# One more gate/up pair of each second-block FFN computed by the seven-product scheme, with its operand order rearranged

### What is the reference?

```python
D_MODEL, SEQ, D_FF, FFN_RESIDUAL, DEPTH = 1024, 512, 2816, 0.5, 2

def swiglu_2(h, w_gu, w_down):
    g, u = jnp.split(h @ w_gu, 2, axis=-1)
    return (jax.nn.silu(g) * u) @ w_down

    for l in range(DEPTH):
        mod = jnp.split(c_act @ w_ada[l] + b_ada[l], N_MOD, axis=-1)
        h = modulate(rms_norm_2(x, ffn1_norm[l]), mod[0], mod[1])
        x = x + FFN_RESIDUAL * (1 + mod[2])[:, None, :] * swiglu_2(h, ffn1_w_gu[l], ffn1_w_down[l])
        ...
        h = modulate(rms_norm_2(x, ffn2_norm[l]), mod[6], mod[7])
        x = x + FFN_RESIDUAL * (1 + mod[8])[:, None, :] * swiglu_2(h, ffn2_w_gu[l], ffn2_w_down[l])
    return rms_norm_2(x, final_norm)
```

### What was edited?

The plain pairs become three instead of four, so 19 pairs take the seven products, and the first of the six parts of hidden columns has three instead of four (the second to fourth have four each). `A22` now stands in the slot of `A11` instead of `S4`; the group (`S2`, `S4`) is made before (`A11`, `S1`), and PE's first product waits for both. The token sums stand ahead of the first plain pair on DVE and ACT, and loads, copies and subtractions of a frame are reordered. After the last frame the squares for the next norm are made by DVE (`squares`: a multiplication and an addition) instead of ACT (the square) and DVE (the addition).

```diff
@@ -31,15 +31,15 @@
 KT = D // P
 FT = 22
 PARTS = ((0, 8), (8, 7), (15, 7))
-SEVEN_PARTS = ((0, 4), (4, 4), (8, 4), (12, 3), (15, 3), (18, 4))
+SEVEN_PARTS = ((0, 3), (3, 4), (7, 4), (11, 4), (15, 3), (18, 4))
 PLAIN = SEVEN_PARTS[0][1]
 PAIRS = FT - PLAIN
 HK, HT = 4, T // 2
 A11, S1, S2, S4, S3, A12 = range(6)
-A22 = S4
+A22 = A11
 PRODUCTS = (("A", A11, "b11"), ("E", S1, "t1"), ("A", S2, "t2"), ("E", S4, "b22"), ("A", S3, "t3"), ("B", A12, "b21"), ("A", A22, "t4"))
 P1, P5, P6, P3, P7, P2, P4 = range(1, 8)
-G1, G2, G3, G4 = range(1, 5)
+G2, G1, G3, G4 = range(1, 5)
 C1, C2, C3, C5 = 0, 1, 2, 3
 RING = 3
 EPS = 1e-6
@@ -504,7 +504,6 @@
 
 
         t_summed, t_high, t_low = sem("t_summed"), sem("t_high"), sem("t_low")
-        tail_squared = sem("tail_squared")
 
         LAST = (N_f1, 2)
 
@@ -642,12 +641,16 @@
                     f0, nf = SEVEN_PARTS[n]
                     load(one(F.down, l * KT + m)[:, f0 * P:(f0 + nf) * P], nf * P)
 
-                def load_a11_s1(q):
+                def load_s1(q):
                     if q < PAIRS:
                         if F.pair(l, q):
                             sp.wait_ge(*s_low.at(low(q - 1, G1)))
-                            sp.wait_ge(*s_summed.at(2 * F.pair(l, q - 1) + 1))
                         sp.dma_start(s_raw[:, S1, :], up_of(q)[:, 0:T]).then_inc(s_landed["s1"].sem, 16)
+
+                def load_a11(q):
+                    if q < PAIRS:
+                        if F.pair(l, q):
+                            sp.wait_ge(*s_low.at(low(q - 1, G4)))
                         sp.dma_start(s_raw[:, A11, :], gate_of(q)[:, 0:T]).then_inc(s_landed["a11"].sem, 16)
 
                 def load_s3_a12(q):
@@ -659,26 +662,28 @@
 
                 def load_a22(q):
                     if q < PAIRS:
-                        sp.wait_ge(*s_low.at(low(q, G2)))
+                        sp.wait_ge(*s_low.at(low(q, G1)))
                         sp.dma_start(s_raw[:, A22, :], up_of(q)[:, T:2 * T]).then_inc(s_landed["a22"].sem, 16)
 
                 for j in range(2 * PLAIN):
                     load(one(F.gu, l * 2 * FT + j))
                 sp.wait_ge(F.norm.acc_ready, F.norm.turns(l) + 1)
-                load_a11_s1(0)
+                load_s1(0)
+                load_a11(0)
                 load_s3_a12(0)
-                for _ in range(3):
+                for _ in range(4):
                     down_load()
-                load_a11_s1(1)
-                down_load()
                 load_a22(0)
-                for _ in range(2):
+                load_s1(1)
+                load_s3_a12(1)
+                for _ in range(2 * PLAIN - 4):
                     down_load()
                 for q, (_, _, tiles) in enumerate(frames):
-                    load_s3_a12(q + 1)
-                    load_a11_s1(q + 2)
+                    load_a11(q + 1)
                     down_load()
                     load_a22(q + 1)
+                    load_s1(q + 2)
+                    load_s3_a12(q + 2)
                     for _ in tiles[1:]:
                         down_load()
                 while down:
@@ -936,14 +941,14 @@
                 def highs_2(q):
                     act.wait_ge(*s_summed.at(2 * F.pair(l, q) + 2))
                     if q:
-                        product_done(q - 1, P4)
+                        product_done(q - 1, P3)
                     highs_of(S2, 2)
 
                 def highs_1(q):
                     act.wait_ge(*s_landed["a11"].at(16 * (F.pair(l, q) + 1)))
                     act.wait_ge(*s1_added.at(16 * (F.pair(l, q) + 1)))
                     if q:
-                        product_done(q - 1, P5)
+                        product_done(q - 1, P4)
                     highs_of(A11, 2)
 
                 def highs_3(q):
@@ -955,54 +960,53 @@
 
                 def highs_4(q):
                     act.wait_ge(*s_landed["a22"].at(16 * (F.pair(l, q) + 1)))
-                    product_done(q, P3)
+                    product_done(q, P1)
                     highs_of(A22, 1)
 
                 def copied(q, p, name, to):
                     product_done(q, p)
                     nc.scalar.activation(st_c[:, q % 2, to, :], bank[name], copy).then_inc(s_copied.sem, 1)
 
-                plain_pair()
                 token_highs(0)
                 token_highs(1)
                 plain_pair()
                 token_highs(2)
                 token_highs(3)
                 plain_pair()
+                highs_2(0)
                 highs_1(0)
-                highs_2(0)
+                highs_3(0)
                 plain_pair()
                 for q, (n, f, tiles) in enumerate(frames):
                     more = q + 1 < PAIRS
-                    highs_3(q)
                     if q < 2:
                         act.wait_ge(t_low, 2 * HK * (F.turn(l) + 1))
                     else:
                         act.wait_ge(F.a_ready, l * FT + f)
                     copied(q, P1, "A", C1)
+                    highs_4(q)
                     copied(q, P5, "E", C5)
                     copied(q, P6, "A", C2)
-                    highs_4(q)
-                    if more:
-                        highs_1(q + 1)
                     pos.step()
                     ahead()
                     copied(q, P7, "A", C3)
+                    if more:
+                        highs_2(q + 1)
                     act.wait_ge(*s_joined.at(3 * F.pair(l, q) + 3))
                     nc.scalar.activation(st_c[:, q % 2, C1:C1 + 2, :], st_c[:, q % 2, C1:C1 + 2, :], ACT.Silu).then_inc(s_silu.sem, 1)
                     if more:
-                        highs_2(q + 1)
+                        highs_1(q + 1)
                     act.wait_ge(*s_gated.at(2 * F.pair(l, q) + 2))
                     slot = a_place(n) + f - SEVEN_PARTS[n][0]
                     nc.scalar.activation(a_hi[:, slot, :], st_c[:, q % 2, C1:C1 + 2, :].rearrange("p a t -> p (a t)"), copy)\
                         .then_inc(s_a_high.sem, 1)
+                    if more:
+                        highs_3(q + 1)
                     for _ in tiles[1:]:
                         pos.step()
                         ahead()
                 nc.scalar.activation(warm[:, :], ident[:, 0:1], ACT.Sqrt)
                 for m in range(KT - 1):
-                    act.wait_ge(evac_done, pos.count(RING + 1))
-                    nc.scalar.activation(acc[:, :] if m == 0 else tb[:, m % 2, :], xT[:, m, :], ACT.Square).then_inc(tail_squared, 1)
                     pos.step()
                     ahead()
                 residual(True, KT - 1, N, next_l, None)
@@ -1521,7 +1525,6 @@
                     if q == 0:
                         pe.wait_ge(t_low, 2 * HK * (F.turn(l) + 1))
                     product(P5)
-                    pe.wait_ge(*s_low.at(4 * pair + G2))
                     pe.wait_ge(*s_copied.at(4 * pair + 1))
                     product(P6)
                     pe.wait_ge(*s_copied.at(4 * pair + 2))
@@ -2321,16 +2324,12 @@
 
                     dve.wait_ge(*s_landed["a11"].at(16 * (F.pair(l, q) + 1)))
                     dve.wait_ge(*s1_added.at(16 * (F.pair(l, q) + 1)))
-                    if F.pair(l, q):
-                        dve.wait_ge(*s_low.at(4 * F.pair(l, q) - 4 + G2))
                     v.tensor_tensor(s_raw[:, S2, :], s_raw[:, A11, :], s_raw[:, S1, :], ALU.add).then_inc(s_summed.sem, 1)
 
                 def sum_4(q):
 
                     dve.wait_ge(*s_landed["a12"].at(16 * (F.pair(l, q) + 1)))
                     dve.wait_ge(*s_summed.at(2 * F.pair(l, q) + 1))
-                    if F.pair(l, q):
-                        dve.wait_ge(*s_low.at(4 * F.pair(l, q) - 4 + G4))
                     v.tensor_tensor(s_raw[:, S4, :], s_raw[:, A12, :], s_raw[:, S2, :], ALU.add).then_inc(s_summed.sem, 1)
 
                 def lows(q, group, first, n):
@@ -2379,64 +2378,52 @@
                     pos.step()
 
                 chain.link(v.tensor_tensor(shift_step[:, :], sh(HK, HK), sh(0, HK), ALU.subtract))
-                plain_pair(0)
                 token_sums(0)
                 token_sums(1)
                 token_lows(0)
                 token_lows(1)
-                plain_pair(1)
+                plain_pair(0)
                 token_sums(2)
                 token_sums(3)
                 token_lows(2)
                 token_lows(3)
-                plain_pair(2)
+                plain_pair(1)
                 sum_2(0)
-                lows(0, G1, A11, 2)
                 sum_4(0)
                 lows(0, G2, S2, 2)
-                plain_pair(3)
+                lows(0, G1, A11, 2)
+                lows(0, G3, S3, 2)
+                plain_pair(2)
                 for q, (n, f, tiles) in enumerate(frames):
                     more = q + 1 < PAIRS
-                    lows(q, G3, S3, 2)
+                    lows(q, G4, A22, 1)
+                    gate_late(q)
+                    added(tiles[0][1])
+                    ahead()
                     if more:
```

(39 more changed lines are left out.)

### What does the profiler show before the change?

One profiled execution on the slowest core, in us unless ns is written; L12 is line 12 of the kernel. 1 busy time (PEld: TensorE's weight loads), 2 busy tenths in 40 slices (PEclk: granted clock), 3 DMA queues, 4 the chain that ended last, 5 costly groups with the idle time before them and its releaser, 6 DMA issues.

```text
span 3480.7 us, 51411 instructions
## 1 busy us (share of the span) xinstructions
PE 3446.8 (99%) x19752; PEld 2913.1 (84%) x19752; DVE 2438.7 (70%) x4219; ACT 1525.4 (44%) x2637; POOL 188.7 (5%) x266
## 2 busy tenths in 40 slices
PE   9999999999999999999999999999999999999999
PEld 7777777888876788888999788899989997878998
DVE  6777776666876567678667667766676667677666
ACT  5555554322343332224445444544454444444444
POOL 0000000000000000000100000010001100000100
PEclk9999999999999999999999999999999999999999
DMA  4222213656521265654555222465446543225553
GB/s 148 83 70 77 80 65 103 204 196 212 184 71 55 78 205 193 214 200 121 152 145 140 82 74 76 131 153 143 125 131 152 146 122 90 66 69 155 152 144 108
DMA packets 207829, 444.91 MB, mean 128 GB/s; under 512 B 28976, under 2 KB 78512, under 8 KB 207600
## 3 DMA queue, kind: packets, MB, share of 16 engines
q1 hardware_dynamic: 171952, 325.55, 29.6%
q0 software_dynamic: 35648, 116.28, 13.4%
HBM read 438.73 MB, written 2.10 MB: 127 GB/s over the span
## 4 chain that ended last, share of the span: by engine, by line
PE 93%; DVE 4%; issue 2%; ACT 2%; DMA 0%; SPq 0%; DVEq 0%; ACTq 0%
PE psP L1371 18%; PE psP L1376 18%; PE psP L1372 18%; PE psS L1502 7%; PE psS L1503 7%; PE psS L1501 7%; PE psP L1583 3%; PE psP L1590 3%; PE psP L1584 3%; PE psS L1929 1%; PE psM L1952 1%; PE psS L1646 1%; PE psS L1812 1%; PE psS L1615 1%; ACT w_hi L812 0%
## 5 line engine op out<-in xcount | busy, mean ns | idle before, releaser
L1371 PE MATMUL psP<-h_hi,w_hi 128*128 128x512 f32 x1512 | 604.2, 400 | 4.9 <-ACT h_hi L869 1.8
L1372 PE MATMUL psP<-h_hi,w_lo 128*128 128x512 f32 x1512 | 589.8, 390 | 0.0
L1376 PE MATMUL psP<-h_lo,w_hi 128*128 128x512 f32 x1512 | 580.1, 391 | 0.0
L1371 PE MATMUL psP<-a_hi,w_hi 128*128 128x512 f32 x1248 | 488.9, 392 | 1.1 <-ACT a_hi L1324 1.1
L1372 PE MATMUL psP<-a_hi,w_lo 128*128 128x512 f32 x1248 | 486.8, 390 | 0.0
L1376 PE MATMUL psP<-a_lo,w_hi 128*128 128x512 f32 x1248 | 485.6, 392 | 0.0
L2045 DVE TENSOR_TENSOR w_lo<-raw,w_hi 128x1024 fp32r<-128x1024 f32 (+3 forms) x408 | 382.9, 938 | 129.4 <-ACT w_hi L812 126.5
L812 ACT ACTIVATE w_hi<-raw 128x1024 fp32r<-128x1024 f32 (+3 forms) x408 | 338.9, 831 | 232.8 <-PE psP L1376 232.8
L818 ACT ACTIVATE ybuf<-psP 128x512 f32<-128x512 f32 x257 | 152.8, 595 | 593.2 <-PE psP L1376 591.9
L2339 DVE TENSOR_TENSOR s_lo<-s_raw,s_hi 128x1024 fp32r<-128x1024 f32 (+1 forms) x288 | 314.5, 1092 | 104.9 <-ACT s_hi L931 104.9
L1371 PEld LDWEIGHTS psP<-h_hi,w_hi 128*128 128x128 f32 x1512 | 284.3, 188 | 82.2 <-issue 26.0
(11 more groups left out here) (384 smaller groups left out, 6262.4 us busy)
## 6 DMA issues: line engine op xcount, KB each, us to landing
s_raw<-in_gu SPq DMA_DIRECT2D x360, 256.0 KB, 3.3
adaw<-in_ada POOLq DMA_DIRECT2D x96, 768.0 KB, 5.7
raw<-in_gu SPq DMA_DIRECT2D x120, 512.0 KB, 3.6
s_raw<-in_gu POOLq DMA_DIRECT2D x144, 256.0 KB, 3.9
raw<-in_down SPq DMA_DIRECT2D x128, 256.0 KB, 2.8
raw<-in_qkv SPq DMA_DIRECT2D x40, 512.0 KB, 3.5
raw<-in_mix_in SPq DMA_DIRECT2D x34, 512.0 KB, 3.6
raw<-in_qkv SPq DMA_DIRECT2D x64, 256.0 KB, 3.0
```

The lines of the kernel that those rows point to most:

```text
L1371: nc.tensor.matmul(psP[:, s, :], hi, rhs[0](kt), start=(n == 0), stop=False)
L1372: nc.tensor.matmul(psP[:, s, :], lo, rhs[0](kt), start=False, stop=False)
L1376: mm = nc.tensor.matmul(psP[:, s, :], w_hi[:, s, kt * P:kt * P + P], rhs[1](kt), start=False, stop=(n == K - 1))
```

### What were the times without the change?

| | |
|---|---|
| median of three runs | 3481.02 us (3480.98 to 3482.44) |
| profiled execution, its own time | 3482.44 us |
| its span | 3480.7 us |
| PE busy | 3446.8 us, 99% |
| DVE busy | 2438.7 us, 70% |
| ACT busy | 1525.4 us, 44% |
| chain that ended last | PE 93%, DVE 4%, issue 2%, ACT 2% |

### Did it help?

Slower: a run takes 2.6% more time than it did.

The changed kernel takes 3572.07 us (3567.27 to 3575.01), the kernel before 3481.73 us beside it: ratio 1.0255, 95% interval 1.0238 to 1.0273. It is slower by 90 us, far above the forecast range. The profiled execution has a span of 3568.9 us, 88.2 us more than before.

The account below looks back on a forecast made before the run. The prediction took PE to bound the second block's FFNs, so saved PE time is the most to gain and new PE waits add. Its terms, -3.6 + 12 + 20 - 1 = +27 us, gave 3508 us, range 3484 to 3535 us.

Parts of the forecast that it names:

- The saved matmuls, -3.6 us: Second block's FFNs: 84 product matmuls at 10.08 us replace a plain pair of 10.97 us, saving 0.9 us per FFN.
- The tail with the squares made by DVE, -1 us: After the last frame: the reworked tail may give back some tenths for each FFN, -1 us in the sum.
- The plain pairs, +12 us: Fourth plain tile: token sums delay its low part, so PE waits 2.8 us, with the first frame 3 us per FFN.
- The stated ground: Plain pairs: DVE, busy 39.17 of 43.90 us, now has only about 33 us for nearly the same work.
- The frames, +20 us: Frames: PE's first product waits for a late weight group, 0.75 us in some seven frames, 5 us per FFN.
- The predicted cause: Frames: `A22` shares `A11`'s slot, so its high part waits for the last product; tiles of twelve matmuls cover it.

### Why was the prediction wrong?

The forecast was 27 us more, and 90 us were measured. The main cause is the new order of a frame: PE's first product now needs the low parts of two groups of weights, and these are made one behind the other late in the frame before, held up from two sides at once. The frames lose 74.3 us by it over four FFNs, 57 us of them PE's waits for just these low parts. With three plain pairs and 19 frames but the old order and slots, the frames lost 9.6 us and the kernel took 3497.93 us instead of 3572.07 us. A further 18.0 us are lost in the plain pairs, from the place of the token sums.

- *The saved matmuls, -3.6 us: 84 short ones for 48 long ones in each FFN.* Nothing speaks against it. The steps of the matmuls are as they were (1.43 to 1.44 us for twelve products), and waits and savings together give 18.0 + 74.3 - 3.6 = 88.7 us against 88.2 us of span.
- *The tail with the squares made by DVE, -1 us.* Not shown. All that lies outside the plain pairs and the frames sums to -0.5 us, but such a stretch differs by 1 to 3 us between kernels whose tail was not changed.
- *The plain pairs, +12 us: PE waits 2.8 us for the low part of the fourth plain tile, as DVE has the token sums ahead of it.* The wait came, at this tile and for this reason, and its four lengths add up to the forecast, 11.1 us for 4 x 2.8; but that is partly luck, as the first FFN, from which it was worked out, waited 3.8 us and the others 2.4 to 2.5 us. In the first FFN the low part came 8.1 us later on the clock of the trace instead of 5.1, part of it because this FFN began 1.6 us later and part because ACT, in its fixed order, reached a table load of 1.28 us only behind the token sums; before, it ran at 1604.99 us, ahead of an eviction that waited for PE anyway. The Trainium skill, "ScalarE: Activation LUTs", section "What ACT_TABLE_LOAD costs", gives about 1283 ns for the load, and the trace agrees with 1.28 us. The term was too small, 12 us for 18.0 us, mostly because nothing was put down for the clock: behind three of the four waits the granted clock fell to half for a while, and five to eight matmuls took 0.43 us each from start to start for 0.23, 1.4 to 1.7 us each time and 4.8 us in all.
- *The stated ground, that three plain pairs leave DVE too little time for nearly the same work.* That step failed for the plain pairs. Moving the token sums one pair earlier, with four plain pairs kept, lost 17.1 us there; three plain pairs with the old order lost 5.1 us there. The shorter stage costs in another place: with the old order PE waited another 1.8 us in the first frame of each FFN for ACT's copy.
- *The frames, +20 us.* This is the step that made the miss: 74.3 us. The prediction took one cause, that `A22` in `A11`'s slot makes the next high part wait for PE's last product, and held that down tiles of twelve matmuls cover it. In the changed kernel ACT never waited for PE ahead of a frame's high parts. It waited for the sums of DVE (121.4 us, 76 times) and for DMA (48.7 us, 63 times), and frames with tiles of twelve waited as well: 0.58 us each in 36 frames, beside 1.76 us each in the 28 frames with tiles of nine.
- *What was overlooked: the way of the data into the first sum.* In one slot, `S1` is loaded, accumulated, summed into two others, split, and only then free for the next load. That round took 16.17 us in a frame where PE has 15.58 us of work. The accumulations (those of `S1` and `S3` together) took 5.8 us from issue to landing in the median, 3.9 us before and 4.1 us with three plain pairs in the old order. The new order also bunches the loads (in one frame five weight blocks and a down tile leave between 2717.09 and 2721.18 us), which may be why; it was not tried by itself. The Trainium skill, "DMA: Bandwidth & Descriptors", section "Anatomy of one DMA — SWDGE (gpsimd) path", gives a fit of about 2.0 us plus the bytes at 436 GB/s, which for 256 KB is an estimate of 2.6 us; for these DMAs, which add onto what stands in the slot, the trace does not agree, with 3.9 us and 5.8 us, and 6.55 us in the frame shown. Taking the accumulation out, its wait and its traffic together, saved 25.3 us of the waits, not all of them.
- *And DVE's order behind the first down tile.* The addition and split of that tile stand ahead of the weight sums, so the same chain is as late even when the data are there: with the accumulation out and the sums moved ahead, 24.8 us more went. Moved ahead with the accumulation kept, they cost 19 us more than the changed kernel, because DVE then stood 246.8 us for the DMA.
- *The predicted cause exists, third in line.* With both holds out, 24.2 us of frame waits stayed, about 16 us of them the wait for PE's last product in the frames with tiles of nine, 0.57 us each. The forecast 0.75 us for some seven frames of each FFN was close for this cause, and tiles of twelve did cover it there; it was not what held the changed kernel.

### What carries over to other kernels?

When an order of work is changed, follow each operand of the next step all the way back to the load that its slot allows, add up the round, and compare it with the work that the busiest engine has in that period: a round that is longer than that work is paid in every such period, here 0.6 us in a frame of 15.6 us of work and 1.8 us in one of 14.2 us. A wait that is found first need not be the one that ends last; two holds of nearly the same length hide each other, and taking one away, or moving work to suit it, can gain little or even lose. Moving work within an engine's fixed order also moves the small things that stand in it, such as a table load: what ran while the engine had to wait anyway can come onto the path.

### What did the runs show that had not been expected?

The clock: after a wait of PE of 2.4 to 3.8 us in the plain pairs, the granted clock fell in three of the four FFNs to the lower of its two levels (1.2 GHz instead of 2.4 GHz) and then rose again, so that in the second FFN a wait of 2.5 us cost about 1.7 us more in eight slower matmuls. Behind the wait of 2.4 us in the fourth FFN it did not fall. The view of the windows of the changed kernel shows it in the second FFN, the mean granted clock in the third column from the end; PE had stood from 2218.8 to 2221.28 us:

```profile
2217.00:2224.00 7.00, 4.54 (x16) 3.32 (x15) 5.79 (x9) 4.37 (x6) 1.79 (x2) 0.82 0.87 196
2224.00:2228.00 4.00, 4.00 (x18) 3.26 (x17) 3.86 (x10) 2.17 (x4) 0.00 (x0) 0.89 0.19 51
```
